# Recurrent part and gate half ahead of the turns in each attention step, hidden states scaled by GpSimd

### What does this kernel compute?

```python
def odd_mixer(hn, positions, w_in, b_gate, g_qa, g_kva, w_q_up, w_kv_up, g_q, g_k, g_mh, w_out):
    bsz, seq, _ = hn.shape
    z = hn @ w_in
...
    q_lat, kv_lat, k_pe, mq, mk, mv, mo, mi, mf = jnp.split(z, np.cumsum(sizes)[:-1].tolist(), axis=-1)
    y_c = latent_attention(q_lat, kv_lat, k_pe, positions, g_qa, g_kva, w_q_up, w_kv_up, g_q, g_k)
    h_m = mlstm_chunkwise(mq.reshape(bsz, seq, MLSTM_HEADS, MLSTM_QK),
...
    y_d = jax.nn.sigmoid(mo) * rmsnorm(h_m, g_mh).reshape(bsz, seq, MLSTM_HEADS * MLSTM_V)
    return jnp.concatenate([y_c, y_d], axis=-1) @ w_out
```

### Which lines change?

In each step the recurrent part, the gate's half and the pair's output now come before the turns of head n+2, on all three engines and in the order of the banks. The scaling of the hidden states `hv` goes from VectorE to GpSimd, which does it after it has split the first three units of the next stage's weights (`odd_out`).

```diff
@@ mla_order
     for n in range(MLA_HEADS):
+        order += beside_head(n)
+        if n in PAIR_AT:
+            order += [("row", PAIR_AT[n]), ("pair", PAIR_AT[n])]
         if n + 2 < MLA_HEADS:
             order += [("q", n + 2), ("k", n + 2)]
-        if n in PAIR_AT:
-            order += [("row", PAIR_AT[n]), ("pair", PAIR_AT[n])]
-        order += beside_head(n) + [("turned", 3 * n + part) for part in range(3)]
+        order += [("turned", 3 * n + part) for part in range(3)]
@@ GpSimd
-                if units and name not in ("even_in", "even_out", "ffn0"):
+                if name == "odd_out":
+                    for u in range(3):
+                        split(base[name][0] + u, D)
+                    pool.wait_ge(rstd_ready, RSQRTS["hv"])
+                    for t in range(NT):
+                        v = hv[:, t, :].rearrange("p (a b) -> p a b", a=4)
+                        nc.gpsimd.tensor_tensor(v, v, rstd[:, 4 * t:4 * t + 4].unsqueeze(2).to_broadcast([P, 4, P]), ALU.mult).then_inc(hv_ready, 1)
+                    split_stage(name, skip=3)
+                elif units and name not in ("even_in", "even_out", "ffn0"):
                     split_stage(name)
@@ TensorE, mla
                     if n + 1 < MLA_HEADS:
                         head_scores(n + 1)
-                    if n + 2 < MLA_HEADS:
-                        head_turn(n + 2)
-                    if n in PAIR_AT:
-                        pair_out(PAIR_AT[n])
                     if n == 0:
                         chunk_scores(0)
                         chunk_scores(1)
...
                     for c, half in MO_HALVES.get(n, []):
                         mo_half(c, half)
+                    if n in PAIR_AT:
+                        pair_out(PAIR_AT[n])
+                    if n + 2 < MLA_HEADS:
+                        head_turn(n + 2)
                     head_turned(n)
@@ ScalarE, mla: head_turn(n + 2) from behind head_scores(n + 1) to behind take_row_of(PAIR_AT[n])
@@ VectorE, mla
                     if n + 1 < MLA_HEADS:
                         head_scores(n + 1)
-                    if n + 2 < MLA_HEADS:
-                        head_turn(n + 2)
...
-                    if n in PAIR_AT:
-                        take_pair(PAIR_AT[n])
                     if n in (2, 3):
                         for c in range(2 * n - 4, 2 * n - 2):
                             take_hidden(c)
+                    for c in mo_ended(n):
+                        take_mo(c)
+                    if n in PAIR_AT:
+                        take_pair(PAIR_AT[n])
+                    if n + 2 < MLA_HEADS:
+                        head_turn(n + 2)
...
-                    for c in mo_ended(n):
-                        take_mo(c)
                     take_turned(n)
-                    if n == 6:
-                        dve.wait_ge(rstd_ready, calls[0])
-                        for t in range(NT):
-                            hv_scale(t)
```

### What does the profiler show before the change?

How to read it: one execution, slowest core, us unless ns; L and a number is a source line. 1 busy time by engine, 2 the same in 40 slices (tenths; PEclk the granted TensorE clock), 3 DMA queues, 4 the chain that set the end, 5 groups by cost and what they waited for, 6 DMA issues and landing times.

```text
span 2152.8 us, 25270 instructions
## 1 busy us (share of the span) xinstructions
PE 2074.7 (96%) x9743; PEld 1695.1 (79%) x9743; DVE 807.4 (38%) x1233; ACT 493.9 (23%) x948; POOL 1503.8 (70%) x803
## 2 busy tenths in 40 slices
PE   8999999999999899999999999999998988999997
PEld 6888888888877667888888877777887767888886
DVE  4342222211445455222211144863365245555301
ACT  6122111111334443111101232133101132222101
POOL 7787777788866324777777877443687766777775
PEclk9999999999999999999999999999999989999998
DMA  4233333333222102333333322111232312222232
GB/s 162 88 98 97 93 95 96 103 99 102 89 83 69 40 30 67 95 97 97 97 103 98 98 88 84 60 60 45 74 93 80 106 59 88 97 97 96 93 97 76
DMA packets 67553, 187.85 MB, mean 87 GB/s; under 512 B 6904, under 2 KB 20496, under 8 KB 67472
## 3 DMA queue, kind: packets, MB, share of 16 engines
q1 hardware_dynamic: 66272, 184.08, 27.2%
q10 hardware_dynamic: 1200, 2.63, 0.4%
HBM read 184.59 MB, written 2.10 MB: 87 GB/s over the span
## 4 chain that ended last, share of the span: by engine, by line
PE 89%; DVE 5%; ACT 2%; POOL 1%; issue 1%; DMA 1%; ACTq 0%; POOLq 0%; DVEq 0%
PE stream_bank L875 28%; PE stream_bank L876 27%; PE stream_bank L877 27%; PE stream_bank L1149 1%; DVE s_arena L2667 1%; DVE s_arena L2640 1%; PE work_bank L1492 1%; ACT s_arena L1784 1%; PE work_bank L869 1%; PE work_bank L1451 0%; POOL s_ring_low L765 0%; PE work_bank L1386 0%; DVE s_hn L2087 0%; DVE s_arena L2649 0%; PE work_bank L857 0%
## 5 line engine op out<-in xcount | busy, mean ns | idle before, releaser
L763 POOL TENSOR_TENSOR s_ring_high<-s_ring,s_zero 128x1024 fp32r<-128x1024 f32 (+2 forms) x361 | 654.7, 1814 | 585.9 <-DMA s_ring<-in_w_up 168.3
L765 POOL TENSOR_TENSOR s_ring_low<-s_ring,s_ring_high 128x1024 fp32r<-128x1024 f32 (+2 forms) x361 | 828.3, 2294 | 28.4
L875 PE MATMUL stream_bank<-s_hn,s_ring_high 128*128 128x512 f32 x1704 | 672.4, 395 | 10.9 <-DVE s_hn L2087 7.0
L876 PE MATMUL stream_bank<-s_hn,s_ring_high 128*128 128x512 f32 x1704 | 666.9, 391 | 0.0
L877 PE MATMUL stream_bank<-s_hn,s_ring_low 128*128 128x512 f32 x1704 | 666.6, 391 | 0.0
L875 PEld LDWEIGHTS stream_bank<-s_hn,s_ring_high 128*128 128x128 f32 x1704 | 321.8, 189 | 84.4 <-issue 11.6
L877 PEld LDWEIGHTS stream_bank<-s_hn,s_ring_low 128*128 128x128 f32 x1704 | 321.4, 189 | 69.2
L876 PEld LDWEIGHTS stream_bank<-s_hn,s_ring_high 128*128 128x128 f32 x1704 | 321.7, 189 | 65.9
L875 PE MATMUL stream_bank<-s_act,s_ring_high 128*128 128x512 f32 x528 | 205.4, 389 | 0.0
L876 PE MATMUL stream_bank<-s_act,s_ring_high 128*128 128x512 f32 x528 | 205.4, 389 | 0.0
L877 PE MATMUL stream_bank<-s_act,s_ring_low 128*128 128x512 f32 x528 | 205.4, 389 | 0.0
(11 more groups left out here) (406 smaller groups left out, 2292.6 us busy)
## 6 DMA issues: line engine op xcount, KB each, us to landing
s_ring<-in_w_up SPq DMA_DIRECT2D x132, 512.0 KB, 3.5
s_ring<-in_w_down SPq DMA_DIRECT2D x24, 512.0 KB, 3.5
s_ring<-in_w_merge SPq DMA_DIRECT2D x24, 512.0 KB, 3.6
s_ring<-in_w_down SPq DMA_DIRECT2D x24, 448.0 KB, 3.3
s_ring<-in_w_ple SPq DMA_DIRECT2D x20, 512.0 KB, 3.5
s_ring<-in_w_even SPq DMA_DIRECT2D x16, 512.0 KB, 3.5
s_ring<-in_w_odd SPq DMA_DIRECT2D x13, 512.0 KB, 3.6
s_ring<-in_w_gla SPq DMA_DIRECT2D x13, 512.0 KB, 3.2
```

The source lines that it names most:

```text
L763: nc.gpsimd.tensor_tensor(hi, ring[:, s, 0:n], zero[:].to_broadcast([P, n]), ALU.add).then_inc(w_high, 1)
L765: nc.gpsimd.tensor_tensor(ring_low[:, s, 0:n], ring[:, s, 0:n], hi.bitcast(F32), ALU.subtract).then_inc(split_ready[s], 1)
L875: nc.tensor.matmul(o, w(0), x(0), start=start, stop=False)
L876: nc.tensor.matmul(o, w(0), x(1), start=False, stop=False)
```

### How long did it take before?

| | before |
|---|---|
| median of three runs | 2149.24 us |
| the profiled execution: time, span | 2154.57 us, 2152.8 us |
| TensorE matmul busy | 2074.7 us (96%) |
| VectorE, ScalarE, GpSimd busy | 807.4, 493.9, 1503.8 us |
| chain that ended last | TensorE 89%, VectorE 5%, ScalarE 2% |
| TensorE busy from 725 to 785 us of the span | 51.13 of 60 us |
| TensorE busy from 805 to 815 us | 7.22 of 10 us |

### Faster or slower?

The kernel now needs 0.53% less time.

The changed kernel takes 2138.43 us (median of five runs, 2137.07 to 2140.33) against 2148.94 us for the kernel before: 10.5 us less. The two medians alone give a ratio of 0.9951; the estimate from all runs is 0.9947, with a 95% interval of 0.9935 to 0.9959. The profiled execution of after took 2138.43 us (span 2136.6 us). That of before took 2154.57 us, 5.6 above its median: between 1300 and 1440 us of the span, in a stage that the change does not touch, it took 5.6 us more than after.

A forecast was written before the change was run, and what follows sets the result against it. The prediction took TensorE, 96% busy, to bound the kernel. Waits 6.3 plus scaling 1.5, minus new waits 1.5, plus clock 1 made 7.3 us saved: 2142 us, range 2138 to 2146.5.

The forecast's parts named there:

- the waits at the recurrent parts: Second layer's attention: TensorE's waits for banks that ScalarE frees late, at scores, states and hidden parts; 6.3 us expected back.
- the clock behind the waits: After the wait at the states the granted clock was 0.83; 1 us counted as gain.
- The step with the chunk scores: TensorE's bank wait at the chunk scores cost 2.86 us; 2.8 us expected back.
- At the states: Wait of 2.63 us; about 2 expected back, as six states share four banks and the last two still wait for VectorE.
- Steps 2 and 3, with the hidden parts: TensorE's bank waits at the hidden parts cost 1.9 us; 1.5 us expected back.
- Scaling by GpSimd: Turning of the hidden states waits 2.0 us for VectorE's scaling; with GpSimd scaling, about 1.5 us of that should go.
- the step of the reciprocal root: VectorE's 16-element step took 2.33 us beside GpSimd's weight split; holding the split should ready the factors some 2 us earlier.
- The split that moves back is not needed for two more units: GpSimd's weight split, now after the scaling, was said not to be needed for two more units; no size given.
- New waits of 1.5 us: A turned head's last part shares a bank with queries just turned; short waits on ScalarE, 1.5 us in all, as loss.

### Why was the prediction right in kind and too small?

**Main cause.** The new order on the engines makes the gain. With the order alone, the scaling left on VectorE, the attention stage (from the first head's scores to the last pair's row) took 88.0 us, against 97.6 us before and 86.5 us with the whole change: 9.6 of 11.1 us. Its steps, counted from 0, begin with the scores of the next head. In steps 0 to 3 TensorE had stood still until ScalarE had copied the turned queries, in whose banks the recurrent parts were to go; with the whole change these four steps got 9.95 us shorter.

**The forecast was 7.3 us, the stage gave 11.1 and the kernel 10.5 us.** The forecast time was 2142 us, in a range of 2138 to 2146.5; the median of 2138.43 lies at the lower edge, and the ratio of 0.9947 puts it just below, at some 2137.9. The direction and the reason for it were right. What failed is the size of two terms: the waits at the recurrent parts, counted as 6.3 us, measured 8.4, and the clock behind the waits, counted as 1 us, measured about 3.1. The terms, in the prediction's order:

- Waits at the recurrent parts, 8.4 us for 6.3. The step with the chunk scores (step 0) gave 3.16 us where 2.8 were expected. At the states the prediction held that the last two of six would still wait for VectorE, so that 2.0 of 2.63 us would go; the wait fell to 0.15 us, by 2.48. Steps 2 and 3, with the hidden parts, gave 2.79 us where 1.5 were expected. There the prediction counted only the two waits named for ScalarE, 1.9 us, and cut even those; a further 0.6 us of waiting beside them, for which the profile names no releaser, vanished with them.
- Scaling by GpSimd, counted as 1.5 us: net 1.5 us (88.0 to 86.5 us), but the agreement is luck. The prediction named two reasons: the step of the reciprocal root, held up for 2.3 us beside a weight split, made the factors late; and GpSimd would not stand behind VectorE's other work. Only the second counted. With the new order and VectorE scaling, the root's step took 0.17 us without any split being moved, and TensorE still waited 2.0 us; with the split held back as well it waited 2.15 us. With the split left ahead of the scaling and GpSimd scaling, TensorE did not wait for the scaling at all. VectorE was late because it scaled behind its copies of the turned probabilities. Moving the scaling is worth 2.2 us, and holding the split back gives 0.7 of it away, as follows.
- "The split that moves back is not needed for two more units": true for TensorE, and beside the point. It stood beside VectorE's low parts, which then took 3.86 us instead of 1.28, and TensorE waited 1.3 us for them. Splitting that unit ahead of the scaling made the stage 85.8 us long, 0.7 us shorter than the change has it.
- New waits of 1.5 us for queries that now share a bank with the turned probabilities: right in sum. Steps 4 and 5 got 1.46 us longer, nearly all of it in step 5, with one wait of 1.0 us for ScalarE's copy. With the gate half put behind the turns again, as cover for that copy, step 5 got 1.33 us shorter.
- Clock, about 3.1 us for 1. Behind the wait at the states the granted clock of the kernel before was 0.53 for 2.6 us; the rest of step 1's gain, 4.00 - 2.48 = 1.5 us, goes with that. A second fall, behind the wait ahead of the turned hidden states (0.64 over 4.8 us), was put at nothing without a reason. With the new order alone that stretch ran at the full clock and was 1.6 us shorter.

These add up to 11.5 us. Some 0.4 us went back in the last step, where with the order alone TensorE's wait ahead of the turned probabilities was 0.84 us in place of 0.44.

**Which part of the order does it.** Two things changed at once: the recurrent parts take banks ahead of the queries, and half a gate column, 2.9 us of TensorE's work in each of steps 0 to 5, moves forward. Either works without the other. With the gate half alone moved ahead of the recurrent part, the old banks kept and the split beside VectorE's hidden parts held back, the stretch from the first scores to the end of step 4 took 63.7 us (70.5 with that split left beside them); with the new order of the banks and the half left last it took 63.3; before it was 71.3, after 61.5. Either puts some us of TensorE's work between the turned queries and the first result that needs their bank. What the two together have over one is, in these runs, cover for VectorE. With the half alone moved, or with the half left last, a four-column step of VectorE took 2.31 or 2.25 us instead of 0.16, and TensorE felt it as a wait of 3.2 or 2.0 us. In the changed kernel such a step took 2.35 us in step 2, and TensorE did not wait. The Trainium skill, "SBUF — State Buffer", section "Who interferes with whom", says that a VectorE instruction with two SBUF inputs contends with a GpSimd instruction that reads SBUF, and that the order of issue decides which of them is blocked. The trace agrees: with the half alone moved, the second half of a split began at 776.90 us and VectorE's step at 776.94; the split ended at 779.24 and the step of 2.31 us at 779.25. A copy out of PSUM during the split's first half took its usual 0.23 us.

**What stays open.** The whole-kernel ratios of the forms differ by more than their stages do (0.9967 with the half last, 0.9947 with the whole change, 0.5 us apart in the stage). Executions vary by several us in later stages, which were not studied. GpSimd's scaling was only run with the new order, so its 1.5 us are its worth on top of that order. What the split beside the root's step cost in the old order was not run by itself.

### What carries over to other kernels?

Where results take turns in a few banks, look for the result whose reader is slowest to come to it, and put everything that does not depend on it, whether other results or plain long work, between it and the next user of its bank. Take a wait's worth as the whole of it, with the unnamed idle time beside it and the clock where the profile shows that it fell behind it. When work is pushed back on GpSimd, look at what VectorE does at the new place: the transfer or product that needs it may be far away, and the neighbour it blocks may be on the path.

### What did the runs show of the hardware that was not expected?

- A step of VectorE on 4 or 16 columns took up to 2.35 us in place of 0.16 to 0.18. It was the root's step in the kernel before (2.33), the product ahead of the exponentials in the changed kernel (2.35) and a step on the hidden parts with the half last (2.25), each beside a weight split of 2.34 to 2.36 us on GpSimd.
- Waits of about the same length had different sequels. After 1.96 us without work ahead of the turned hidden states TensorE had a granted clock of 0.64 over the next 4.8 us in the kernel before, and 1.00 over 6 us with the order alone; after 2.15 us, with the split held and VectorE scaling, it had 0.53 over 3.6 us. The two falls cost about the same, by estimate 1.7 us (0.36 of 4.8, 0.47 of 3.6). Why the middle one kept its clock stays open.
- GpSimd scaled 128x512 by a broadcast column in 1.04 us each (4.03 us for four), VectorE in 0.68 us each (2.48 us for four).
